# A two-layer conv and attention model with mixture of experts: the modulation weights are taken in six batches instead of three, most of them later

## Chip, cores and metric

One NeuronCore of a Trainium2 chip runs the whole program. The metric is the device time of one execution in microseconds (us). TensorE is called PE, its weight loads PEld, VectorE DVE, ScalarE ACT, GpSimd POOL and SyncE SP, as the profile calls them.

## The reference, cut to what matters

```
for i in range(2):
    # six vectors of 1024 each for latent and for context tokens
    m_lat = split(silu(c)     @ ada_w[i] + ada_b[i], 6)
    m_ctx = split(silu(c_ctx) @ ada_w[i] + ada_b[i], 6)
    h = rms_norm(x) * (1 + m[1]) + m[0]
    y = conv_module(h) if i == 0 else diff_attention(h)
    x = x + m[2] * y
    h2 = rms_norm(x) * (1 + m[4]) + m[3]
    x = x + m[5] * moe(h2)          # 16 experts, top 2 of the best group
return rms_norm(x_latent)
```

There are 256 context and 256 latent tokens of width 1024, all in float32. `ada_w` is 2 x 1024 x 6144, that is 48 MB of weights that meet only two vectors. The conv module is a product to 2048 columns with a gate, a depthwise convolution with 31 taps, a layer norm, SiLU and a product back to 1024. Layer 1 is attention with 8 heads of two score maps each, for the latent tokens alone. Every layer ends in 16 experts with three matrices of 2 MB each (gate, up, down), 96 MB a layer.

## The kernel before, in words

All weights come in pieces of 2 MB and go into eight slots: six of `ring` (0 to 5), the tile `W` (slot 6) and the tile `H` (slot 7). SP issues every weight piece, one after the other, in the order of `SEQ_A`, the experts of layer 0, `SEQ_B`, the experts of layer 1. Before each load it waits until the piece that held the slot was read (`free`, from the table `last_read`). As SP works in order, a load that waits holds back all behind it. The experts' slots follow from `ORDER`: the first eight pieces of a layer (numbered 0 to 7: gate, up and down of expert 0, of expert 1, gate and up of expert 2) take the eight slots in that order, and each later piece takes the slot of a piece that was used up two experts before.

The modulation: `ada_w` has 24 pieces of 1024 x 512, 12 for each layer. `ada_rows(g)` (L655) multiplies one piece into sums of a PSUM bank, with eight matmuls of 32 x 512 (L666) that use the piece as moving operand; the activated `c` and `c_ctx` (`sc`) are the stationary one. The pieces of a batch (`BATCHES`) gather in one bank. When the batch is complete, ACT copies the bank to `adaR` (`ada_rows_copy`, L1090), PE turns it with four small matmuls (`ada_turn`, L670 and L676) and DVE adds the bias into `mod` (`take_mods`, L1346). Before, there are three batches: pieces 0 to 3 at the start (shift and scale of the first norm), 4 to 11 in the first convolution's product, one behind each of its eight column chunks, and 12 to 23 (all of layer 1): three between mean and variance of the layer norm, three between variance and second product, three before the first router, three in the first route.

The work around it, in order: turn x; norm; the conv module's first product (L910, 16 groups of 8 matmuls). The depthwise taps are split: DVE does six column chunks (L1666), ACT and POOL chunks 2 and 4 (ACT multiplies, POOL adds, L562, with two buffers between them) and PE half of chunk 7 by diagonal matrices (L924) that ACT writes after its last product. Then the layer norm (L919, L935), the second product (L947), the norm of the ffn (L683), the router (L694), turned rows written to `token_rows` in DRAM by ACT, the choice on DVE, the ranking on PE (L718 to L723), the list of rows (L729). POOL gathers each expert's rows from `token_rows` (L570), PE turns them (L653), multiplies gate and up (L756), DVE and ACT make the gated product, PE multiplies down (L772), POOL scatters the result to `expert_rows` (L598). When all experts are done (`m.end`), SP loads the results by token (`load_results`, L532), ACT and DVE weight and add them, PE turns them and DVE adds them to X. Layer 1: qkv product (L970, L974), rotary (L984), then the score loop: `PLAN` gives for each of 16 units (head, half) the scores (L993), row maxima and weights on DVE, exponentials on ACT, the turned weights (L653) and for each head the values (L1011). Head factors (L1022) and the output product (L1031) follow, then router and experts as in layer 0 but with 256 tokens and at most 64 rows an expert in one pass (96 in layer 0).

`HELD = 4` makes SP wait before piece 4 of layer 0 until the token rows are written:

```
if l == 0 and n == HELD:
    sp.wait_ge(m.hs_w, 16 * TL[0])
```

Of the kernel before, what the change touches and what calls it, by code (L numbers as in the profile page):

```python
# [92 lines left out]
BATCHES = [(0, 4), (4, ADA_PC), (ADA_PC, DEPTH * ADA_PC)]  # L93


def ada_key(g):
# [96 lines left out]
def build(nc, a, out):  # L193
    with ExitStack() as ctx:
# [79 lines left out]
        adaR = [zrow[:, 0:512], R[:, :], sg[:, 1, :]]  # L274
# [192 lines left out]
        def _(sp):  # L467
# [18 lines left out]
            def experts(l):  # L486
                m = moes[l]

                def load_piece(n):
# [7 lines left out]
                    if l == 0 and n == HELD:  # L497
                        sp.wait_ge(m.hs_w, 16 * TL[0])
# [152 lines left out]
        def _(pe):  # L651
# [3 lines left out]
            def ada_rows(g):  # L655
# [5 lines left out]
                if g == g0 and b == 2:  # L661
                    pe.wait_ge(ada_r, 2)
                for k in range(KC):
                    q = k % QUADS
                    at = 2 * (QW // 2 - 1 - (g - g0))
                    mm = pe.matmul(ps[q * QW:(q + 1) * QW, min(b, 1), :], sc[:, k, at:at + QW], piece(key)[:, k, :],  # L666
                                   start=(g == g0 and k < QUADS), stop=(g == g1 - 1 and k >= QUADS))
                mm.then_inc(ada_p, 1)

            def ada_turn(b):  # L670

                pe.wait_ge(ada_r, b + 1)
                if b == 2:
                    pe.wait_ge(ada_c, 2)
                for q in range(FC):
                    mm = pe.matmul(ps[:, 0 if b else 7, q * QW:(q + 1) * QW], adaR[b][:, q * P:(q + 1) * P], C(C_SEL, QW),  # L676
# [9 lines left out]
            def experts(l):  # L686
# [26 lines left out]
                if l == 0:  # L713
                    for g in range(21, 24):
# [19 lines left out]
                if l == 0:  # L734
                    ada_turn(2)
# [84 lines left out]
                if l == 0:  # L820
                    pe.wait_ge(ada_c, 3)
# [39 lines left out]

                for g in range(KC * T // 2):
# [37 lines left out]
            for j in range(KC):  # L900
# [12 lines left out]
                ada_rows(4 + j)  # L913
# [17 lines left out]
            for g in range(12, 15):  # L931
# [893 lines left out]
```

## Time and profile before

| | us |
|---|---|
| three runs | 1195.3, 1197.85, 1197.91; median 1197.85 |
| the profiled execution, its own time | 1197.75 |
| its span | 1196.0 |
| busy in the span | PE 1013.3, DVE 380.9, ACT 270.2, POOL 174.5 |
| mean granted TensorE clock | 0.922 of 2.4 GHz |
| HBM traffic | 308.61 MB, mean 258 GB/s |

The span runs from the first to the last instruction that the profile holds, and all times in rows are from its start. In a row of the timeline stand the start, the time until the end of the last of the joined instructions, engine, line of the kernel, operation, tiles and count; in brackets the idle time of the engine before it and what ended it. PE does one float32 matmul in several records, so counts there are twice those of the program. The start of the first expert's matmuls (L756) is at 334.5, that of the second layer's at 925.73.

### The profile page before, as it was taken

What the parts mean: (1) busy time and instruction counts of PE and PEld (TensorE: products, weight loads), DVE (VectorE), ACT (ScalarE), POOL (GpSimd) and SP (SyncE); (2) the same over time, 40 slices, a digit from 0 to 9 for tenths busy, and PEclk for the clock granted to TensorE, in tenths of its full rate; (3) what the DMA queues carried; (4) which work ended last, traced back from release to release, by engine and by line L of the source; (5) the groups of instructions that cost most, each with busy time, mean ns of one, the idle gap of its engine ahead of it and who ended that gap; (6) DMA issues with size and microseconds to landing.
All of it is one profiled execution on the core that took longest, in us unless ns stands there. A gap on an engine that the chain in (4) does not pass through costs nothing.

```text
span 1196.0 us, 11997 instructions
## 1 busy us (share of the span) xinstructions
PE 1013.3 (85%) x4600; PEld 484.1 (40%) x4600; DVE 380.9 (32%) x829; ACT 270.2 (23%) x488; POOL 174.5 (15%) x161
## 2 busy tenths in 40 slices
PE   5699998999689999769927999998694998787893
PEld 3244435343444444224314546444483343233333
DVE  2179899312431211011115113327414311011113
ACT  3304554515301111001016002124513010000003
POOL 2005881000121121121110000000001111011000
PEclk9799998999779999889967999999797998889996
DMA  9984635925978999999866212111124799999943
GB/s 323 385 297 142 238 139 211 351 71 225 365 282 335 385 394 406 390 392 399 317 217 258 71 70 97 45 70 71 71 86 167 281 411 405 403 406 408 421 206 110
DMA packets 64661, 308.61 MB, mean 258 GB/s; under 512 B 6424, under 2 KB 6773, under 8 KB 52306
## 3 DMA queue, kind: packets, MB, share of 16 engines
q1 hardware_dynamic: 56192, 290.47, 62.9%
q0 software_dynamic: 6896, 12.86, 3.3%
q10 hardware_dynamic: 1506, 4.36, 0.9%
q8 instruction: 46, 0.75, 0.3%
q14 instruction: 21, 0.17, 0.0%
HBM read 301.31 MB, written 14.73 MB: 264 GB/s over the span
## 4 chain that ended last, share of the span: by engine, by line
PE 59%; DMA 21%; POOL 6%; DVE 5%; ACT 4%; issue 3%; SPq 2%; POOLq 0%; PEldq 0%; DVEq 0%; ACTq 0%
PE ps L756 18%; DMA ring<-in_moe_w_up 16%; PE ps L974 7%; POOL V L562 6%; PE ps L772 6%; PE ps L970 5%; PE ps L947 5%; PE ps L653 4%; PE ps L1031 2%; DVE ps L1666 2%; PE ps L666 2%; SPq L479 2%; DMA ring<-in_ada_w 2%; PE ps L1011 2%; PE ps L683 1%
## 5 line engine op out<-in xcount | busy, mean ns | idle before, releaser
L756 PE MATMUL ps<-ring,UB 128*64 128x512 f32 (+1 forms) x1136 | 273.1, 562 | 41.9 <-DMA ring<-in_moe_w_up 31.3
L756 PEld LDWEIGHTS ps<-ring,UB 128*64 128x64 f32 (+1 forms) x1136 | 92.1, 136 | 168.6 <-issue 159.7
L570 POOL DMA_INDIRECT UB<-token_rows,idx x32 | 32.2, 1005 | 706.7 <-DVE idx L1466 445.3
L1543 DVE COPY V<-ps 128x384 f32<-128x384 f32 (+1 forms) x32 | 15.7, 492 | 374.8 <-PE ps L653 374.8
L1666 DVE SCALAR_TENSOR_TENSOR ps<-UB,cw,ps 128x512 f32<-128x512 f32 (+1 forms) x174 | 117.0, 711 | 3.3
L910 PE MATMUL ps<-H,ring 128*128 128x512 f32 x256 | 115.0, 608 | 1.8 <-ACT H L1117 1.8
L1150 ACT ACTIVATE V<-ps 64x512 f32<-64x512 f32 (+1 forms) x46 | 24.1, 524 | 356.8 <-PE ps L756 356.8
L772 PE MATMUL ps<-ring,V 128*64 128x512 f32 (+1 forms) x544 | 97.0, 535 | 2.5 <-issue 2.0
L974 PE MATMUL ps<-H,ring 128*128 128x256 f32 (+1 forms) x256 | 88.9, 501 | 6.3 <-ACT H L1117 5.2
L562 POOL TENSOR_TENSOR V<-V,zrow 128x512 f32<-128x512 f32 x60 | 76.4, 1273 | 102.5 <-ACT zrow L1211 94.1
L910 PEld LDWEIGHTS ps<-H,ring 128*128 128x128 f32 x256 | 49.1, 194 | 67.1 <-issue 62.5
L598 POOL DMA_INDIRECT expert_rows<-V,wrow x48 | 47.9, 999 | 178.7 <-ACT V L1162 131.6
L756 PE MATMUL ps<-H,UB 128*64 128x512 f32 (+1 forms) x176 | 62.6, 554 | 7.2 <-DMA ring<-in_moe_w_up 7.2
L974 PEld LDWEIGHTS ps<-H,ring 128*128 128x128 f32 x256 | 48.5, 195 | 42.5 <-issue 36.0
L756 PE MATMUL ps<-W,UB 128*64 128x512 f32 (+1 forms) x160 | 62.5, 568 | 3.4 <-DMA ring<-in_moe_w_up 2.3
L653 PE MATMUL ps<-cst,UB 128*128 128x128 f32 x320 | 46.7, 287 | 20.8 <-DMA UB<-token_rows,idx 15.1
L970 PE MATMUL ps<-ring,H 128*128 128x512 f32 x128 | 56.0, 593 | 0.8 <-ACT W L1277 0.8
L947 PE MATMUL ps<-H,ring 128*128 128x512 f32 x128 | 55.2, 593 | 0.0
L653 PEld LDWEIGHTS ps<-cst,UB 128*128 128x128 f32 x320 | 40.7, 187 | 28.5 <-issue 18.5
L772 PEld LDWEIGHTS ps<-ring,V 128*64 128x64 f32 (+1 forms) x544 | 30.9, 128 | 52.6 <-issue 47.6
L1162 ACT COPY V<-ps 128x512 f32<-128x512 f32 x32 | 18.7, 585 | 147.9 <-PE ps L772 147.9
L653 PE MATMUL ps<-cst,W 128*128 128x128 f32 x80 | 16.2, 389 | 42.4 <-DVE W L1613 36.2
(223 smaller groups left out, 1057.7 us busy)
## 6 DMA issues: line engine op xcount, KB each, us to landing
ring<-in_moe_w_up SPq DMA_DIRECT2D x25, 2048.0 KB, 21.2
ring<-in_moe_w_down SPq DMA_DIRECT2D x24, 2048.0 KB, 26.0
ring<-in_moe_w_gate SPq DMA_DIRECT2D x24, 2048.0 KB, 23.0
ring<-in_ada_w SPq DMA_DIRECT2D x20, 2048.0 KB, 15.8
ring<-in_conv_pw_w SPq DMA_DIRECT2D x6, 2048.0 KB, 19.0
ring<-in_diff_w_qkv SPq DMA_DIRECT2D x6, 2048.0 KB, 16.4
W<-in_moe_w_gate SPq DMA_DIRECT2D x5, 2048.0 KB, 26.4
W<-in_ada_w SPq DMA_DIRECT2D x4, 2048.0 KB, 8.3
```

Source lines behind the costliest of these rows:

```text
L562: pool.tensor_tensor(Vt[:, j, :], Vt[:, j, :], tap_tmp[:, n % 2, :], ALU.add).then_inc(tap_s, 1)
L570: pool.indirect_dma_start(hrow[0:M, e % 2, :], None, Hs[:, :], bass.IndirectOffsetOnAxis(ap=idx[0:M, e:e + 1].bitcast(U32), axis=0), bound ...
L598: pool.indirect_dma_start(Yparts[h], bass.IndirectOffsetOnAxis(ap=wrow[:, e, h:h + 1].bitcast(U32), axis=0), y_part(e % 2, h), None, bound ...
L653: return pe.transpose(out, in_, ident[0:n, 0:n])
L756: mm = pe.matmul(dst, hT[:, b, k * P:(k + 1) * P][:, half_rows(h)], w[:, k, c * n:(c + 1) * n], start=(k == 0), stop=(k == KC - 1))
L772: mm = pe.matmul(down_out(h)[c * n:(c + 1) * n, :], eaT[:, k * P:(k + 1) * P][:, half_rows(h)], down[:, k, c * w:(c + 1) * w], start=(k == ...
L910: mm = pe.matmul(ps[:, 3 + 2 * (j % 2) + h, :], w[:, k, (j % 4) * P:(j % 4 + 1) * P], H[:, k, :], start=(k == 0), stop=(k == KC - 1))
L947: mm = pe.matmul(ps[:, 4 + j % 4, :], piece(key)[:, k, (j % 4) * P:(j % 4 + 1) * P], H[:, k, :], start=(k == 0), stop=(k == KC - 1))
L970: mm = pe.matmul(ps[:, bank, :], H[:, k, g * P:(g + 1) * P], piece(key)[:, k, :], start=(k == 0), stop=(k == KC - 1))
L974: mm = pe.matmul(ps[:, bank, c0:NTOK], piece(key)[:, k, g * P:(g + 1) * P], H[:, k, c0:NTOK], start=(k == 0), stop=(k == KC - 1))
L1150: i = act.activation(dst, x, ACT.Silu)
L1666: i = v.scalar_tensor_tensor(dst, src, w, o, ALU.mult, ALU.add)
```

## The change

There are six batches now: 0 to 3, 4 and 5, 6 to 11, 12 to 15, 16 to 21, 22 and 23. Pieces 4 and 5 stand behind the last two chunks of the convolution's product, 6 to 8 and 9 to 11 at the two places of the layer norm, none before the first router or in the first route, 12 to 15 behind the first expert stage while the results load, 16 to 19 in halves behind scores 8 to 15, 20 and 21 ahead of the output product, 22 and 23 in the second route. The turn of the third batch lies in the second product, of the fourth ahead of the results' turns, of the fifth in the output product and of the sixth behind the second row list. The slots are dealt anew, and two holds of SP change: the piece that goes into `H` waits for the written token rows in both layers, and the piece `HELD[l]` (7 in layer 0, 6 in layer 1) waits for the gathers of the first two experts.

```diff
-BATCHES = [(0, 4), (4, ADA_PC), (ADA_PC, DEPTH * ADA_PC)]
+BATCHES = [(0, 4), (4, 6), (6, 12), (12, 16), (16, 22), (22, 24)]
+ROWS_BANK = [0, 1, 1, 1, 7, 1]
+TURN_BANK = [7, 0, 0, 0, 6, 0]
...
-         + [(ada_key(7), 4), (ada_key(8), 5), (ada_key(9), 6), (("pw2", 0, 0), 2), (("pw2", 0, 1), 3)]
-         + [(ada_key(g), slot) for g, slot in zip(range(10, 24), (4, 5, 6, 4, 5, 0, 1, 6, 4, 5, 0, 1, 2, 3))])
-SEQ_B = [(("qkv", 0, n), slot) for n, slot in zip((0, 2, 4, 1, 3, 5), (0, 1, 4, 5, 2, 3))] + [(("wo", 0, 0), 0), (("wo", 0, 1), 1)]
-ORDER = [[6, 4, 5, 0, 7, 1, 2, 3], [4, 5, 2, 3, 6, 0, 1, 7]]
+         + [(("pw2", 0, 0), 2), (("pw2", 0, 1), 3)]
+         + [(ada_key(g), slot) for g, slot in zip(range(7, 12), (4, 5, 0, 1, 6))])
+SEQ_B = ([(ada_key(g), slot) for g, slot in zip(range(12, 16), (4, 0, 1, 2))]
+         + [(("qkv", 0, n), slot) for n, slot in zip((0, 2, 4, 1, 3, 5), (3, 5, 4, 0, 1, 2))]
+         + [(("wo", 0, 0), 3), (("wo", 0, 1), 5)]
+         + [(ada_key(g), slot) for g, slot in zip(range(16, 24), (4, 0, 1, 2, 4, 0, 1, 2))])
+RESULTS_AT = 5
+ORDER = [[4, 5, 0, 1, 6, 2, 3, 7], [6, 4, 0, 3, 5, 7, 1, 2]]
-HELD = 4
+HELD = [7, 6]
...
         PLAN.append(("scores", _u))
+        if _u >= UNITS // 2:
+            PLAN.append(("ada", _u - UNITS // 2))
...
-        adaR = [zrow[:, 0:512], R[:, :], sg[:, 1, :]]
+        adaR = [zrow[:, 0:512], R[:, :], R[:, :], zrow[:, 0:512], sg[:, 1, :], sg[:, 1, :]]
...
-                    if l == 0 and n == HELD:
-                        sp.wait_ge(m.hs_w, 16 * TL[0])
+                    if n < RING + 2 and slot == RING + 1:
+                        sp.wait_ge(m.hs_w, 16 * sum(TL[0:l + 1]))
+                    if n == HELD[l]:
+                        for rows in m.h_in:
+                            sp.wait_ge(rows, 16)
...
             for n, (key, _) in enumerate(SEQ_B):
-                if n == 2:
+                if n == RESULTS_AT:
                     load_results(0)
...
-                if l == 0:
-                    for g in range(21, 24):
+                if l == 1:
+                    for g in range(22, 24):
                         ada_rows(g)
                 pe.wait_ge(m.pair_r, l + 1)
...
                 row_list(0)
-                if l == 0:
-                    ada_turn(2)
+                if l == 1:
+                    ada_turn(5)
...
                 pe.nop().then_inc(m.end, 1)
 
+                if l == 0:
+                    for g in range(12, 16):
+                        ada_rows(g)
+                    ada_turn(3)
...
-                ada_rows(4 + j)
+                if j >= KC - 2:
+                    ada_rows(j - 2)
...
-            for g in range(12, 15):
+            for g in range(6, 9):
                 ada_rows(g)
...
-            for g in range(15, 18):
+            for g in range(9, 12):
                 ada_rows(g)
             for j in range(KC):
                 key = ("pw2", 0, j // 4)
                 landed(pe, key)
+                if j == 2:
+                    ada_turn(2)
...
             norm("ffn0", Vt, 0, 2)
-            for g in range(18, 21):
-                ada_rows(g)
             experts(0)
...
+            def ada_half(i):
+                ada_rows(16 + i // 2, (i % 2) * (KC // 2), (i % 2 + 1) * (KC // 2))
...
+            for g in range(20, 22):
+                ada_rows(g)
             for j in range(KC):
                 key = ("wo", 0, j // 4)
                 landed(pe, key)
+                if j == 1:
+                    ada_turn(4)
+                if j == 2:
+                    pe.wait_ge(ada_c, 5)
```

ACT's `ada_rows_copy` and DVE's `take_mods` move along with the turns.

PE from the norm of the ffn to the first expert's rows, before:

```order
L683 MATMUL ps<-V,cst 128x512 x8
L666 MATMUL ps<-ring,sc 32x512 x24
L694 MATMUL ps<-H,rw 32x512 x8
L653 MATMUL ps<-cst,H 128x128 x8
L710 MATMUL ps<-cst,R 128x16 x4
L653 MATMUL ps<-cst,H 128x128 x24
L666 MATMUL ps<-ring,sc 32x512 x24
L718 MATMUL ps<-pair,cst 128x64
```

The same place in the changed kernel:

```order
L695 MATMUL ps<-V,cst 128x512 x8
L706 MATMUL ps<-H,rw 32x512 x8
L664 MATMUL ps<-cst,H 128x128 x8
L722 MATMUL ps<-cst,R 128x16 x4
L664 MATMUL ps<-cst,H 128x128 x24
L730 MATMUL ps<-pair,cst 128x64
```

The two blocks of three ada pieces (24 matmuls each) are gone from ahead of the router and of the ranking.

SP from the second product's weights to piece 7 of the first experts, before (`conv_pw_w` are the conv module's two products):

```order
L479 DMA ring<-in_conv_pw_w 128x8x512 x2
L479 DMA ring<-in_ada_w 128x8x512 x2
L479 DMA W<-in_ada_w 128x8x512
L479 DMA ring<-in_ada_w 128x8x512 x4
L479 DMA W<-in_ada_w 128x8x512
L479 DMA ring<-in_ada_w 128x8x512 x6
L501 DMA W<-in_moe_w_gate 128x4096
L501 DMA ring<-in_moe_w_up 128x4096
L501 DMA ring<-in_moe_w_down 128x4096
L501 DMA ring<-in_moe_w_gate 128x4096
L501 DMA H<-in_moe_w_up 128x4096
L501 DMA ring<-in_moe_w_down 128x4096
```

The same place in the changed kernel:

```order
L487 DMA ring<-in_conv_pw_w 128x8x512 x4
L487 DMA ring<-in_ada_w 128x8x512 x4
L487 DMA W<-in_ada_w 128x8x512
L512 DMA ring<-in_moe_w_gate 128x4096
L512 DMA ring<-in_moe_w_up 128x4096
L512 DMA ring<-in_moe_w_down 128x4096
L512 DMA ring<-in_moe_w_gate 128x4096
L512 DMA W<-in_moe_w_up 128x4096
L512 DMA ring<-in_moe_w_down 128x4096
L512 DMA ring<-in_moe_w_gate 128x4096
L512 DMA H<-in_moe_w_up 128x4096
```

Nine ada pieces fewer stand between the conv weights and the experts' first piece, and the piece for `H` is now the eighth instead of the fifth.

PE in the score loop from scores 8 (L993, L1009 in the changed kernel), before and then in the changed kernel:

```order
L993 MATMUL ps<-V,UB 128x512 x2
L1011 MATMUL ps<-sg,W 128x256 x4
L653 MATMUL ps<-cst,UB 128x128 x4
L993 MATMUL ps<-V,UB 128x512 x2
L653 MATMUL ps<-cst,UB 128x128 x4
L993 MATMUL ps<-V,UB 128x512 x2
```

```order
L1009 MATMUL ps<-V,UB 128x512 x2
L677 MATMUL ps<-ring,sc 32x512 x4
L1027 MATMUL ps<-sg,W 128x256 x4
L664 MATMUL ps<-cst,UB 128x128 x4
L1009 MATMUL ps<-V,UB 128x512 x2
L677 MATMUL ps<-ring,sc 32x512 x4
```

Half an ada piece, four matmuls, stands behind each pair of score matmuls.

## Rows read from the trace of the kernel before

**Rows 1.** The page, DMA rate in 40 slices of the span.
```profile
GB/s 323 385 297 142 238 139 211 351 71 225 365 282 335 385 394 406 390 392 399 317 217 258 71 70 97 45 70 71 71 86 167 281 411 405 403 406 408 421 206 110
```

**Rows 2.** Timelines of POOL, PE and DVE in the first convolution.
```profile
101.06 84.83 POOL L562 TENSOR_TENSOR V<-V,zrow 128x512 f32<-128x512 f32 x60 [94.07 <-ACT zrow L1211]
...
184.25 16.04 PE L924 MATMUL ps<-UB,H 128*128 128x256 f32 x62 [5.00 <-ACT H L1231]
200.12 0.97 PE L676 MATMUL ps<-cst,R 128*128 128x32 f32 x8
...
145.86 0.75 DVE L1646 SCALAR_TENSOR_TENSOR UB<-ps,colA,sg 128x512 f32<-128x512 f32 x1 [4.88 <-PE ps L910]
```

**Rows 3.** Timeline of PE from the ffn norm to the first expert's rows.
```profile
289.51 5.36 PE L666 MATMUL ps<-ring,sc 128*32 128x512 f32 x48
294.69 7.46 PE L694 MATMUL ps<-H,rw 128*32 128x512 f32 x16
...
306.66 5.36 PE L666 MATMUL ps<-ring,sc 128*32 128x512 f32 x48
311.95 0.43 PE L718 MATMUL ps<-pair,cst 128*128 128x64 f32 x2
...
331.86 1.94 PE L653 MATMUL ps<-cst,UB 128*128 128x128 f32 x8 [11.01 <-DMA UB<-token_rows,idx]
```

**Rows 4.** ACT and DVE beside it; PE and its clock (seventh column) behind the third norm.
```profile
293.08 7.97 ACT L1117 ACTIVATE H<-H,mod,modA 128x256 f32<-128x256 f32 x16 [0.83 <-DVE H L1344]
...
311.19 0.22 DVE L1430 TENSOR_TENSOR pair<-oh 128x64 f32<-128x64 f32 x1
...
648.26 5.64 PE L974 MATMUL ps<-H,ring 128*128 128x256 f32 x12 [4.79 <-ACT H L1117]
...
648.00:652.00 4.00, 3.74 (x8) 2.00 (x8) 3.90 (x10) 4.00 (x10) 0.00 (x0) 0.50 0.03 8
```

**Rows 5.** The chain of waits, the first gather of each layer.
```profile
320.21 11.51 DMA UB<-token_rows,idx
...
920.25 2.89 DMA UB<-token_rows,idx
```

**Rows 6.** Timeline of SP, pieces 7 and 8 of the first experts.
```profile
316.07 0.66 SPq L501 DMA_DIRECT2D ring<-in_moe_w_up  x1
347.66 0.33 SPq L501 DMA_DIRECT2D W<-in_moe_w_down  x1
```

**Rows 7.** SP, the chain, line L598's landings (min, median, max) and PE behind the first experts.
```profile
561.70 0.38 SPq L501 DMA_DIRECT2D ring<-in_moe_w_down  x1
...
608.32 2.29 DMA expert_rows<-V,wrow
...
DMA to landing us min/median/max: 2.3/9.0/11.3
...
625.91 1.97 PE L653 MATMUL ps<-cst,W 128*128 128x128 f32 x8 [20.20 <-DVE W L1613]
```

**Rows 8.** PE in the score loop, start of L1031 in the chain, clock in two windows.
```profile
823.66 1.99 PE L1011 MATMUL ps<-zrow,W 128*128 128x256 f32 x8 [1.01 <-ACT zrow L1294]
845.57 3.78 PE L1011 MATMUL ps<-sg,W 128*128 128x256 f32 x8 [2.10 <-ACT sg L1294]
...
864.74 29.55 PE ps L1031 x128
...
848.00:856.00 8.00, 6.09 (x19) 4.36 (x18) 1.89 (x5) 2.73 (x5) 0.00 (x0) 0.50 0.00 0
864.00:868.00 4.00, 3.26 (x8) 2.66 (x9) 2.58 (x4) 1.37 (x3) 0.00 (x0) 0.62 0.02 4
```

**Rows 9.** Layer 1: PE's ranking, SP's piece 8, the chain's last wait for weights.
```profile
914.01 0.63 PE L718 MATMUL ps<-pair,cst 128*128 128x32 f32 x2 [5.88 <-DVE pair L1430]
...
934.88 0.33 SPq L501 DMA_DIRECT2D ring<-in_moe_w_down  x1
...
1125.01 23.54 DMA ring<-in_moe_w_up
```

More of the change, by code:

```diff
@@ L653, in turn, with ada_rows @@
                 return pe.transpose(out, in_, ident[0:n, 0:n])
-            def ada_rows(g):
+            def ada_rows(g, first=0, end=KC):
                 b = [g >= i for i, _ in BATCHES].count(True) - 1
@@ L660, in ada_rows @@
                 landed(pe, key)
-                if g == g0 and b == 2:
-                    pe.wait_ge(ada_r, 2)
-                for k in range(KC):
+                if g == g0 and b >= 2 and first == 0:
+                    pe.wait_ge(ada_r, b)
+                for k in range(first, end):
                     q = k % QUADS
                     at = 2 * (QW // 2 - 1 - (g - g0))
-                    mm = pe.matmul(ps[q * QW:(q + 1) * QW, min(b, 1), :], sc[:, k, at:at + QW], piece(key)[:, k, :],
+                    mm = pe.matmul(ps[q * QW:(q + 1) * QW, ROWS_BANK[b], :], sc[:, k, at:at + QW], piece(key)[:, k, :],
                                    start=(g == g0 and k < QUADS), stop=(g == g1 - 1 and k >= QUADS))
-                mm.then_inc(ada_p, 1)
+                if end == KC:
+                    mm.then_inc(ada_p, 1)
             def ada_turn(b):
                 pe.wait_ge(ada_r, b + 1)
-                if b == 2:
-                    pe.wait_ge(ada_c, 2)
+                if b >= 2:
+                    pe.wait_ge(ada_c, b)
                 for q in range(FC):
-                    mm = pe.matmul(ps[:, 0 if b else 7, q * QW:(q + 1) * QW], adaR[b][:, q * P:(q + 1) * P], C(C_SEL, QW),
+                    mm = pe.matmul(ps[:, TURN_BANK[b], q * QW:(q + 1) * QW], adaR[b][:, q * P:(q + 1) * P], C(C_SEL, QW),
                                    start=True, stop=True)
@@ L1013, in values @@
                 mm.then_inc(o_p, 1)
-            parts = {"product": product, "rotate": rotate, "scores": scores, "weights": weights, "values": values}
+            def ada_half(i):
+                ada_rows(16 + i // 2, (i % 2) * (KC // 2), (i % 2 + 1) * (KC // 2))
+            parts = {"product": product, "rotate": rotate, "scores": scores, "weights": weights, "values": values,
+                     "ada": ada_half}
             for part, n in PLAN:
@@ L1091, in ada_rows_copy @@
                 act.wait_ge(ada_p, BATCHES[b][1])
-                act.copy(adaR[b], ps[:, min(b, 1), :]).then_inc(ada_r, 1)
+                if b >= 3:
+                    act.wait_ge(ada_t, b)
+                act.copy(adaR[b], ps[:, ROWS_BANK[b], :]).then_inc(ada_r, 1)
             def squares(c0, ready):
@@ L1137, in experts @@
                 table(SILU)
-                if l == 0:
-                    ada_rows_copy(2)
+                if l == 1:
+                    ada_rows_copy(5)
                 act.wait_ge(m.num_r, l + 1)
@@ L1180, in experts @@
                     act.nop()
+                if l == 0:
+                    ada_rows_copy(3)
                 for t in range(T):
@@ L1256, in _ @@
             take_factor("ffn0", 2, 0)
+            act.wait_ge(modA_r, 3)
             modulate("ffn0", 0, 1, 0)
@@ L1351, in take_mods @@
                 v.wait_ge(ada_t, b + 1)
-                sums = ps[:, 0 if b else 7, 0:FC * QW].rearrange("p (q n s) -> p n q s", q=FC, s=2)[:, 0:n]
+                sums = ps[:, TURN_BANK[b], 0:FC * QW].rearrange("p (q n s) -> p n q s", q=FC, s=2)[:, 0:n]
                 bias = colA[:, A_ADA + l * MODC + a0:A_ADA + l * MODC + a1].rearrange("p (n q) -> p n q", q=FC)
@@ L1466, in experts @@
                 v.tensor_scalar(idx[:, :], list_out(0), float(FAR), None, ALU.add).then_inc(m.idx_r, 1)
-                if l == 0:
-                    take_mods(2)
+                if l == 1:
+                    take_mods(5)
                 for h in range(NH):
@@ L1608, in experts @@
                     v.nop()
+                if l == 0:
+                    take_mods(3)
                 for t in range(T):
@@ L1698, in _ @@
             take_mods(1)
-            link(gain(0, 1))
             v.tensor_tensor(gb2[:, :, :], mod[0][:, 2 * KC:3 * KC, :],
@@ L1713, in _ @@
             for j in range(KC):
+                if j == 2:
+                    take_mods(2)
+                    gain(0, 1).then_inc(modA_r, 1)
                 v.wait_ge(pw2_t, j + 1)
@@ L1721, in _ @@
             chunk_done(v, n_h, "ffn0", KC - 1)
-            link(gain(1, 0))
-            gain(1, 1).then_inc(modB_r, 1)
+            gain(1, 0).then_inc(modB_r, 1)
             v.wait_ge(moes[0].mix_x, 2 * KC)
@@ L1782, in _ @@
                 v.scalar_tensor_tensor(o, o, subg[:, 0:1], r, ALU.mult, ALU.mult).then_inc(o_n, 1)
+            take_mods(4)
+            gain(1, 1).then_inc(modB_r, 1)
             for j in range(KC):
```

6 lines of the change are left out of this document (4 added, 2 removed).

## Prediction

> **What bounds the kernel now.** I read the page first. Its bytes per slice show two stretches near 400 GB/s, the two expert stages, and little in attention, 45 to 97 GB/s in slices 22 to 29 (counted from 0) [rows 1]. The modulation weights (24 pieces of 2 MB, "ada" below) all load before the first expert stage. So the change can gain in two ways: it takes loads from a place where something waits for the DMA engines, and it takes TensorE (PE) work from places where PE is what others wait for. I then read, stage by stage, what ends last.
>
> In the first convolution it is neither. The 60 additions of POOL are one block of 84.83 us without a hole, started by a product that follows DVE's third gated chunk, and behind them stands the PE block L924, which sat idle 5.00 us waiting for ACT [rows 2]. PE with its eight ada pieces is not the last there. In the layer norm and in attention PE and the vector engines alternate. In the first route the longest single wait of the kernel stands: PE waits 11.01 us for gathered token rows [rows 3]. In the expert stages PE and the weight stream share the bound, and the end of the second one is a landing of weights [rows 9].
>
> The profiled execution took 1197.75 us (span 1196.0), 0.1 us under the median of the three runs, so the sum below is against 1197.75 and stands for the median too. About 0.3% (3.6 us) is what a measurement of this kernel can tell from no change.
>
> **Part by part.**
>
> *Convolution: 0.* Eight pieces become two, at the last two chunks. A piece is 1.8 us of PE (5.36 us for three [rows 3]), so PE ends 6 x 1.8 = 11 us earlier. One DVE wait of 4.88 us for PE goes [rows 2], so DVE's chain ends earlier too. But POOL's block begins behind DVE's work on chunk 2, in which DVE has no wait, and L924 waits for the products which run in step with POOL. Cover gone: none of it was on the path; late next is the same block. PE now idles some 16 us before L924. Its 16.04 us already hold a start after 5.00 us of idleness; whether a longer one costs more no row shows, so I take 0 and bound it by -0.5 and +1.
>
> *Layer norm and second product: +1.0.* Both places still hold three pieces. The turn of the third batch (four matmuls, 0.97 us for the same at L676 [rows 2]) is new among the L947 matmuls, where PE has no idle time: +1.0. ACT's copy and DVE's sums fit beside 55 us of PE.
>
> *Before and in the first route: +2.3.* The pieces before the router filled PE from 289.51 to 294.69. ACT's scaled chunks start at 293.08 and end at 301.05 [rows 4], so the router can't end before 302.0, and it ended at 302.15 [rows 3]: taking 5.3 us of PE out gives 0.2 us at most. Against it stands the clock. After 4.79 us of idleness ahead of the third norm's products (L974) PE was granted 0.50, 1.2 GHz, in 648 to 652 [rows 4]. The same 4.6 us of idleness is new here. With some 4.9 us at half clock PE does 2.45 us less work; 294.1 + 7.3 + 2.45 = 303.8, so +1.7. Likewise the three pieces in the route ended at 311.95 where the pair was ready at 311.4 (-0.5), but the ranking matmuls then start at half clock, as in layer 1, where two records of L718 take 0.63 us against 0.43 [rows 3, 9]. The whole ranking is 1.5 us, twice that at half clock throughout, so I take +1.2. Together +2.3; bounds -0.7 (clock stays up) and +3.5. The Trainium skill ("TensorE: Matmul & The Clock Gate", the section on what is actually happening) has half rate as the default state and activity as what releases it. By that rule taking filler matmuls out of a wait is no pure gain, and the rows on either side of this wait agree.
>
> *The first gather: -8.3.* This is the main term. Before, SyncE (SP) put four weight pieces, 8 MB, on the queue within 2 us, the last at 316.07 [rows 6], just ahead of the gather of the first expert's rows, which took 11.51 us at 320.21. In layer 1 the same gather, with no weights in flight, took 2.89 us [rows 5]. After the change, pieces 0 to 6 have slots that come free in the layer norm and the second product, so they land by 290, and piece 7 is held until both gathers have landed. 96 rows instead of 64: I take 3.2 us, so -8.3. Nothing is late next: the hidden-row copies on DVE are ready by 323 and piece 8 waits for PE's first expert anyway (347.66 [rows 6]), when all eight slots are full in both orders. So the stage starts 8.3 us earlier and is as long as before. Bounds 0 and -8.6. The Trainium skill ("DMA: Bandwidth & Descriptors", "Issuing engines are not separate DMA queues") has DMAs of SP, ACT and POOL interleave on the same 16 engines; the pair 11.51 and 2.89 agrees with it.
>
> *End of the first expert stage: +1.5.* Four ada pieces follow the last expert piece (issued 561.70 [rows 7]) at once, and one qkv piece comes behind. At 2 MB and 400 GB/s a piece takes 5.2 us. The last expert piece lands near 584, the last ada piece (its slot comes free near 593.5) near 604 and the qkv piece near 610, where before the queue had run dry. The last write of expert rows took 2.29 us alone; such writes take 9.0 in the median [rows 7]. The queue drains 1 to 2 us after that write starts at 608.32: +1.5, bounds 0 and +6.5. PE then does 4 pieces, about 9.5 us with a cold start, inside the 20.20 us in which it waits for the results [rows 7]; the turn, ACT's copy and DVE's sums end about when the first results land. Hidden; without that cover up to +2.
>
> *Attention: -1.7.* Eight half pieces (0.9 us each) stand behind scores 8 to 15. PE waits 1.01 us for ACT there [rows 8]; they fit, just: +0.3 in all. Where the clock fell (0.50 in 848 to 856) the last values (L1011) take 3.78 us instead of 1.99. Half a piece more just ahead keeps it up for the first of these: -1.8. The pieces 20 and 21 run while ACT makes the head factors, and the output product at 864.74, which began at a mean of 0.62 [rows 8], starts warm: -1.2. A turn of 1.0 us lies in that product. Sum -1.7; bounds -5 and +7.
>
> *Second route: -0.8.* Pieces 22 and 23 fill most of PE's 5.88 us of idleness; ranking at full clock then saves 0.8. Their turn lies in the gather's wait.
>
> *Second expert stage: +0.7.* Before, piece 8 was issued at 934.88 with all eight slots full, and the last "up" piece landed at 1125.01 + 23.54 = 1148.55 [rows 9]: 39 landings, 5.48 us each, DMA all the way. Now pieces 6 and 7 are held until the gathers land (about 924.5 by rows 5). 924.5 + 41 x 5.48 = 1149.2, so +0.7. Before, four pieces were prefetched inside attention; now none is, but the engines idle enough between 862 and 925 to load the first six.
>
> Sum: 1.0 + 2.3 - 8.3 + 1.5 - 1.7 - 0.8 + 0.7 = -5.3, so **1192.4 us**. Own range, 1189 to 1196.
>
> **Rivals.**
> 1. *The gather's gain isn't there.* What else differs between the layers (96 rows instead of 64) makes it slow, or the time is waited out later in the weight stream. For it: most of the stage runs near 400 GB/s. Against: piece 8 is released by PE, not by DMA. Sum without the term: 1200.7; half of it, 1196.5.
> 2. *The half pieces lengthen the score loop.* PE's waits there are shorter than a half piece plus a switch of weights. 8 x 0.9 = +7.2 instead of +0.3: 1199.3. Against: the wait is over 1 us.
> 3. *The second weight stream starts too late* (the slower side). Only if pieces 6 and 7 land before the first expert's gate and up end do they cost nothing. 934.88 - 924.5 = 10.4 us of room stands against 2 x 5.48 = 11.0 of loads, right at the point that decides. If the room isn't used, because the gathers land late or the early pieces back up behind the output product's slots, both lie in the bound stream: +11.0 instead of +0.7, 1202.7.
> 4. *The clock stays up* at both places where PE is given or loses a filler: the router's +1.7 goes and attention's tail gives 4.3 instead of 1.8. 1192.4 - 4.2 = 1188.2. The Trainium skill's rule on activity (the page on the clock named above) allows this as much as the forecast.
>
> **How the numbers follow.** Forecast 0.52, rival 1 0.15, rival 2 0.08, rival 3 0.12, rival 4 0.13. The range 1187.0 to 1200.5 takes in the forecast, rivals 1 (to its edge) and 2 and most of 4; it leaves out rival 3. Faster by over 0.3% (below 1194.2): most of the forecast, 0.47, rival 4, 0.13, a little of rival 1, 0.02: 0.62. Within 0.3%: 0.26. Slower, nearly all rival 3: 0.12.
>
> **What would show it.** The convolution: L924's successor starts at 184 to 185 with some 16 us of idleness ahead. The router line ends near 304 and the first gather lands in about 3 us; the first expert's first matmul stands near 328 instead of 334.5. The results stage loses 1 to 2 us. In the score loop the values stay 7.3 us apart. The output product begins near 857. The last "up" landing is some 225 us behind the second layer's gathers. Wrong it would be if the first expert stage, measured from its first matmul to its last, grew by what the gather gave.

## The result, and the profile after

The changed kernel takes 1200.84 us in the median of 20 runs, against 1195.75 us in 20 runs of the kernel before on the same chip: ratio 1.0036, 95% interval 1.0025 to 1.0046. It is slower by 0.36%, where 1192.4 us and "faster" were forecast. The forecast of -5.3 us started from 1197.75 us, 2.0 us above this median of the kernel before; against it the change was to take some 1190.5 us. The profiled execution took 1199.14 us (span 1197.5), 1.4 us more than the one before. A second series of the same kernel on another chip (12 runs) gave 1.0010, 0.9988 to 1.0033.

The page, DMA rate in 40 slices of the change. Counted from 0, slices 4, 6, 9 and 10 carry much less than before (by slice 10 seven expert pieces are there and SP waits), and slices 27 to 29, in attention, carry modulation pieces:

```profile
GB/s 324 385 180 140 1 231 52 418 71 70 119 210 366 390 399 402 401 395 403 383 270 342 71 70 83 59 70 211 248 195 187 404 408 406 407 405 400 423 200 109
```

Timelines of POOL and PE of the change, from the first convolution to the first expert. They answer to [rows 2 to 4]:

```profile
99.47 84.86 POOL L573 TENSOR_TENSOR V<-V,zrow 128x512 f32<-128x512 f32 x60 [92.49 <-ACT zrow L1241]
...
182.69 15.34 PE L940 MATMUL ps<-UB,H 128*128 128x256 f32 x62 [17.33 <-ACT H L1261]
...
293.01 7.83 PE L706 MATMUL ps<-H,rw 128*32 128x512 f32 x16 [4.79 <-ACT H L1145]
...
310.18 0.69 PE L730 MATMUL ps<-pair,cst 128*128 128x64 f32 x2 [4.74 <-DVE pair L1464]
...
324.39 1.94 PE L664 MATMUL ps<-cst,UB 128*128 128x128 f32 x8 [5.78 <-DMA UB<-token_rows,idx]
327.03 13.59 PE L768 MATMUL ps<-ring,UB 128*64 128x512 f32 x96 [0.70 <-issue]
```

The reader is to see the 17.33 us of idleness in which the moved pieces used to run, ahead of a block that starts no later for it; the router (L706), slowed to half clock yet ending at 300.8 where it ended at 302.15; and the first gathered rows on PE at 324.39, 7.5 us earlier.

The chain of waits of the change, at the first gather, at the end of the first expert stage and at the two last waits of layer 1. It answers to [rows 5, 7, 9]:

```profile
319.71 4.55 DMA UB<-token_rows,idx
...
605.42 5.29 DMA expert_rows<-V,wrow
...
611.04 3.58 PEldq L851
...
614.76 0.34 SPq L543
...
619.66 9.46 DMA H<-expert_rows
...
920.11 2.95 DMA UB<-token_rows,idx
...
1129.66 20.38 DMA H<-in_moe_w_up
```

The gather takes 4.55 instead of 11.51 us. But the last write of expert rows starts only 2.9 us earlier (605.42 against 608.32) and takes 5.29 instead of 2.29 us, and behind it stands a row that the forecast didn't have: 3.58 us at L851, the branch with which PE's sequencer jumps over layer 0's overflow loop. SP's loads of the results wait for PE's end there. The same branch in the chain of the kernel before:

```profile
610.94 0.42 PEldq L840
```

By the time SP loads the results, all that the gather gave is gone.

### The profile page after: what moved, and what is told of

Read it like the earlier page. It is cut to its first block, busy times and chain, and to the rows that moved or that the text cites. A ratio compares the mean times of both kernels' runs of the same rounds, so it can differ in the third digit from the quotient of the medians.

```text
span 1197.5 us, 12069 instructions
## 1 busy us (share of the span) xinstructions
PE 1017.8 (85%) x4624; PEld 488.1 (41%) x4624; DVE 381.2 (32%) x832; ACT 271.8 (23%) x491; POOL 174.3 (15%) x161
## 4 chain that ended last, share of the span: by engine, by line
PE 58%; DMA 22%; POOL 6%; DVE 5%; ACT 3%; issue 2%; SPq 2%; PEldq 0%; POOLq 0%; DVEq 0%; ACTq 0%
PE ps L768 18%; DMA ring<-in_moe_w_up 11%; PE ps L990 7%; POOL V L573 6%; DMA H<-in_moe_w_up 6%; PE ps L784 5%; PE ps L965 5%; PE ps L986 5%; PE ps L664 4%; PE ps L1057 2%; DVE ps L1702 2%; PE ps L677 2%; DMA ring<-in_ada_w 2%; SPq L487 2%; PE ps L1027 2%
## 5 line engine op out<-in xcount | busy, mean ns | idle before, releaser
L925 PE MATMUL ps<-H,ring 128*128 128x512 f32 x256 | 112.0, 600 | 1.8 <-ACT H L1145 1.8
L768 PE MATMUL ps<-W,UB 128*64 128x512 f32 (+1 forms) x192 | 68.4, 550 | 4.4 <-DMA ring<-in_moe_w_up 3.9
L677 PE MATMUL ps<-ring,sc 128*32 128x512 f32 x352 | 47.0, 663 | 21.4 <-issue 12.1
L965 PE MATMUL ps<-H,ring 128*128 128x512 f32 x128 | 55.4, 594 | 0.0
L1241 ACT ACTIVATE zrow<-UB,cw 128x512 f32<-128x512 f32 x60 | 43.2, 722 | 36.9 <-POOL V L573 36.9
```

The lines of the kernel that those rows point to most:

```text
L677: mm = pe.matmul(ps[q * QW:(q + 1) * QW, ROWS_BANK[b], :], sc[:, k, at:at + QW], piece(key)[:, k, :], start=(g == g0 and k < QUADS), stop= ...
L768: mm = pe.matmul(dst, hT[:, b, k * P:(k + 1) * P][:, half_rows(h)], w[:, k, c * n:(c + 1) * n], start=(k == 0), stop=(k == KC - 1))
L925: mm = pe.matmul(ps[:, 3 + 2 * (j % 2) + h, :], w[:, k, (j % 4) * P:(j % 4 + 1) * P], H[:, k, :], start=(k == 0), stop=(k == KC - 1))
L965: mm = pe.matmul(ps[:, 4 + j % 4, :], piece(key)[:, k, (j % 4) * P:(j % 4 + 1) * P], H[:, k, :], start=(k == 0), stop=(k == KC - 1))
L1241: act.activation(tap_tmp[:, n % 2, :].rearrange("p (s t) -> p s t", s=2), src, ACT.Copy, scale=w).then_inc(tap_m, 1)
```

## Experiments

One execution scatters: POOL's block starts between 96.8 and 101.9 us in the seventeen traces, whose programs up to there hardly differ, and the granted clock falls at other places. Most kernels have a single trace. So stages are compared below from one event to the next, with means over all traces that share the stage. Ratios are to the kernel before on the same chip.

**1. The wait on the gathers alone.** The kernel before, its held piece of layer 0 waiting for the gathers as well:

```diff
                     if l == 0 and n == HELD:
                         sp.wait_ge(m.hs_w, 16 * TL[0])
+                        for rows in m.h_in:
+                            sp.wait_ge(rows, 16)
```

> The kernel before with one thing of the change: SP holds pieces 4 to 7 of layer 0 until both first gathers have landed (issued near 324 instead of 314.7). Theory A (the gather was slow because 8 MB of weights stood ahead of it, and what the changed kernel lost again lies in its other parts): the first gather takes 3 to 5 us instead of 11.5, the first expert starts near 327, the last write of expert rows stays at 2.3 us, and the whole is 5 to 8 us faster than before, near 1189. Rival B (an earlier start is waited out in the weight stream of the first expert stage, as the bytes set its end): the first expert starts near 327, but its last matmul stays within 2 us of 605.7 and the time within 0.2% of before.

Ratio 0.9987, 0.9967 to 1.0006. The chain of waits of this kernel:

```profile
317.46 4.33 DMA UB<-token_rows,idx
...
603.83 2.29 DMA expert_rows<-V,wrow
...
606.45 0.42 PEldq L842
```

Two added waits give the gather's whole gain (4.33 us for 11.51), without a piece moved, and the write stays at 2.3 us, as theory A had it. The 5 to 8 us in the whole did not come: the ratio lies within rival B's 0.2% and can't be told from 1. From the first expert's first matmul (324.56) to the write's start it is 279.3 us, against 273.8 before: 5.5 us of the gain are given back inside the stage, in this pair of traces.

**2. The branch.** The change with PE's program longer by 128 empty instructions ahead of the loop:

```diff
+            for _ in range(128):
+                pe.nop().then_inc(shift, 1)
             pe.wait_ge(pw1_g, KC)
```

> The changed kernel with 128 idle instructions on PE in the 17 us in which it waits for ACT's diagonals, which moves all later PE code by 128 instructions and so gives the branch over the overflow loop behind the first experts the same place in a block of 256 as in the kernel before. Theory A (the 3.58 us at PE's branch L851 behind the first experts is a fetch of code that was not there yet, and its place in the block decides): L851 takes under 0.6 us, and the results load 3 us earlier; the time is 2 to 3 us under the changed kernel's 1200.8. Rival B (the fetch is slow because weights load meanwhile, or it is chance): L851 still takes 3 to 4 us and the time stays at 1200.8.

Ratio 1.0013, 0.9991 to 1.0036. The branch took 0.42 us, as theory A had it. The 128 instructions took 19.6 us here, in a wait of 17, so some 0.6 us of the gain is paid back. The counterpart puts them into the kernel before, and nothing else:

```diff
+            filler(56)
...
+                if l == 0:
+                    filler(48)
                 pe.wait_ge(m.num_r, l + 1)
                 rows(0)
...
+            filler(24)
             pe.wait_ge(pw1_g, KC)
```

> The kernel before, with 128 empty instructions on PE ahead of the first overflow loop, in three waits of PE (56 at the start, 48 in the wait for the gathered rows, 24 before the diagonal matmuls); nothing else. If the 3.58 us at the branch come from where its target lies in PE's program, the branch of the kernel before goes from 0.42 to about 3.6 us here, and the time rises by 1 to 3 us: ratio 1.001 to 1.003. Rival: the stall belongs to what the queue carries there in the change (loads of modulation pieces right behind the write). Then the branch stays at 0.42 and the ratio at 1.000.

Ratio 1.0038, 1.0022 to 1.0053: slower, by more than the expected 1.001 to 1.003, though the interval reaches into it. The chain of waits of this kernel:

```profile
607.19 2.29 DMA expert_rows<-V,wrow
...
609.81 3.68 PEldq L849
```

The write is short as before and no modulation piece is on the queue, and the branch takes 3.68 us. So the stall comes from where the branch lies in PE's program, not from what the change moves on the DMA queues. The DMA queues of the change in 611.0 to 614.7 us, during the branch:

```profile
DMA packets 2, 0.02 MB, mean 7 GB/s; under 512 B 0, under 2 KB 0, under 8 KB 0
q8 instruction: 1, 0.02, 2.2%
q14 instruction: 1, 0.01, 0.9%
```

A queue that carries instructions, q8, fetches one block of 16 KB, which I take to be PE's; the other packet is a smaller one of another instruction queue, and no weights or rows move. In all seventeen traces a block on q8 starts 1.0 to 1.5 us behind the start of this branch: inside it in the eight that have the stall, when it is over in the nine others. The Trainium skill ("Runtime: NRT & Kernel Launch", "Instruction fetch mechanics") says that a taken branch to a target outside the blocks at hand forces a fetch before execution goes on; the traces agree, with 3.5 to 3.8 us in the eight that have the stall and 0.33 to 0.42 us in the nine that don't. Last, the change with the 128 instructions where PE idles (56 at its start, 72 before the diagonal matmuls):

> The change with the shift of PE's program alone, its 128 empty instructions in places where PE idles (56 at the start, 72 before the diagonal matmuls, against 128 in the second place in e2_shift128, where they took 19.6 us). Theory: the branch over layer 0's overflow loop takes 0.4 us, the write of expert rows still 5 us; the time is 2 to 4 us under the change's, ratio to before 0.999 to 1.001. Rival (the 3 us only move into the wait for the results): as the change, 1.002 to 1.004.

Ratio 0.9990, 0.9971 to 1.0009, branch 0.42 us. From the end of the write to the landing of the last results it is 19.0 us in the mean of seven traces with the stall and 16.6 us in eight without: of some 3.2 us at the branch 2.4 reach the next stage.

**3. The last write of expert rows.**

```diff
-RESULTS_AT = 5
+RESULTS_AT = 4
```

> The changed kernel with RESULTS_AT = 4: the first qkv piece is issued behind the loads of the results instead of ahead of the last writes of expert rows. Theory A (the last write took 5.29 us instead of 2.29 because that piece was on the queue): the write takes 2.3 to 3.5 us, the results start 2 to 3 us earlier, the time is 1.5 to 3 us under the changed kernel's. Rival B (the four modulation pieces ahead of it are enough to keep the engines busy until 608): the write stays at 4 to 5.3 us and the time is unchanged within 1 us.

Ratio 0.9997, 0.9974 to 1.0020; theory A came out at the write. The chain of waits of this kernel:

```profile
602.31 2.27 DMA expert_rows<-V,wrow
...
604.91 3.66 PEldq L851
```

One qkv piece fewer is on the queue (SP issued it at 595.74 in the change, behind four modulation pieces), and the write is back at 2.27 us. In seven traces with the change's order it took 4.8 to 5.7, mean 5.2 us. With the branch mended too:

> The change with two parts: PE's program lengthened by 128 empty instructions ahead of the first overflow loop (56 at the start, 72 before the diagonal matmuls, places where PE idles 8.7 and 17 us), and the first experts' results loaded one weight piece earlier (place 4 instead of 5). Theory (both costs are real and add up): the branch over layer 0's overflow loop takes about 0.4 us instead of 3.58, the last write of expert rows 2.3 us instead of 5.3, the results land 4 to 6 us earlier against the first expert's start than in the change, and the ratio to the kernel before is near 0.996 to 0.998 (1.0036 less 0.0023 less 0.0039 as measured one by one), some 1192 us. Rival A: both only move the time in which PE waits for the results, so the second adds nothing to the first: ratio 0.9997. Rival B: both are scatter between builds: ratio 1.003.

Ratio 0.9981, 0.9966 to 0.9996; write 2.28, branch 0.42 us. The last results land 297.0 us behind the first expert's start, 302.1 in the change. The two costs are real and add up; what is left of the change is a gain of 0.2%, just short of the 0.2 to 0.4% expected.

**4. No wait on the gathers,** in either layer of the change:

```diff
-                    if n == HELD[l]:
-                        for rows in m.h_in:
-                            sp.wait_ge(rows, 16)
```

> The changed kernel without the hold on pieces 7 (layer 0) and 6 (layer 1): they are issued as soon as slot and token rows allow. Theory A (the second weight stream is bytes from its first held piece on, so releasing pieces 6 and 7 some 10 us earlier ends it earlier): layer 1's last landing comes 1.5 to 10 us earlier relative to the second gathers, the first gather of layer 0 with one piece of 2 MB beside it takes 5 to 8 us instead of 4.55; net 0 to 6 us under the changed kernel. Rival B (layer 1's gather pays for it): its gather of 2.95 us grows to 6 us or more, and the net is zero or slower.

Ratio 1.0055, 1.0032 to 1.0079. The chain's first gathers of the two layers:

```profile
320.72 4.70 DMA UB<-token_rows,idx
...
921.76 7.79 DMA UB<-token_rows,idx
```

In layer 0 the wait does nothing: SP issued piece 7 at 313.37, alone and 7.4 us ahead of the gather. There the gain comes from the order, in which only one piece is left to load. In layer 1, where two pieces are left, the gather takes 4.8 us more without the wait. The weights loaded earlier give some of it back: from the gather's start to the last write of expert rows it is 251.1 us, against 248.6 with the wait. So rival B came out, and theory A's net gain did not.

**5. Where the first expert stage gives back.** The change, the first expert held back by repeated copies on DVE:

```diff
+                if l == 0:
+                    v.wait_ge(m.h_t, 2)
+                    for _ in range(6):
+                        for h in range(2):
+                            link(rows_copy(0, h))
                 rows(0)
```

> The change, with 12 repeated copies of the first expert's turned rows on DVE in layer 0 (the same values, about 7 us), so that the first expert's gate and up start some 7 us later, where they stood before the change, while the weight stream starts as in the change. Theory (the first expert stage is held by the weight stream for most of its length, so most of the gather's gain is waited out in it): the last down product starts only 0 to 3 us later than in the change, set against the landing of the first rows, and the total is up by at most 3 us (ratio to before 1.004 to 1.006). Rival (PE bounds the stage, and what the change lost in it was its half clock at the start): the whole 7 us reach the last down product: ratio 1.009 to 1.010.

Ratio 1.0099, 1.0066 to 1.0132 (6 runs). The timeline of PE, then the chain:

```profile
323.73 1.94 PE L664 MATMUL ps<-cst,UB 128*128 128x128 f32 x8 [5.86 <-DMA UB<-token_rows,idx]
333.94 13.23 PE L768 MATMUL ps<-ring,UB 128*64 128x512 f32 x96 [8.26 <-issue]
```
```profile
608.86 5.66 DMA expert_rows<-V,wrow
```

Both expectations miss. The first expert starts 7.6 us late, and the stage from there to the write is 274.9 us, 2.5 shorter than in the change (277.4 in the mean of nine traces with its order, 274.9 to 279.1). So 5.1 of 7.6 us reach the end. Not most of a later start is hidden, as I had it, but at most about a third; one trace at the edge of the scatter tells no more, and the total, nearer to the rival's number, is more than the trace explains. That the start decides and not the order of the pieces, twelve traces with the early start say (274.9 to 279.3 us, the kernels of the old order with a wait among them) against three with the late one (273.8 to 274.9). To see whether the third is waiting for weights, I took those waits away in both kernels:

```diff
-                    sp.dma_start(slot_tile(slot), expert_srcs(l, e)[k]).then_inc(w_in[slot], 16)
+                    half = slice(0, FE * KC // 2) if l == 0 and n >= 8 else slice(0, FE * KC)
+                    sp.dma_start(slot_tile(slot)[:, half], expert_srcs(l, e)[k][:, half]).then_inc(w_in[slot], 16)
```

> The change, but in the first expert stage every weight piece from the ninth on loads only half of its columns (half the bytes), so that no weight is late there; the other half of the products uses what lies in the slot, and all results behind layer 0's experts are others. Read is the first expert stage alone, from the first expert's first matmul to the start of the last write of expert rows: 277.6 us in the mean of four traces of the change, 274.3 in two of the kernel before. Theory (the longer stage is weight waits: the stream gives back what the gather gave): with half the bytes the stage takes 255 to 262 us and is equally long, within 1 us, here and in the kernel before with the same cut. Rival (the clock after PE's waits): it stays 2 to 4 us longer than in the kernel before with the same cut.

> The kernel before with the same cut of the bytes in layer 0. Theory: as long, within 1 us, as the change with the cut; the gather still takes 11 us here. Rival: 2 to 4 us shorter than the change with the cut.

Chain of the change with half the bytes, then of the kernel before with half the bytes:

```profile
326.95 12.37 PE ps L769 x96
...
580.50 2.28 DMA expert_rows<-V,wrow
```
```profile
333.20 13.30 PE ps L757 x96
...
586.50 2.29 DMA expert_rows<-V,wrow
```

The stages are 253.55 and 253.30 us, a little under the expected 255 to 262. Without weight waits they are equally long in this pair, and a start 6.25 us earlier arrives as 6.0 us at the end; with them the difference is 3.1 us (277.4 against 274.3 in the mean of two traces). The list of PE's waits in the stage, for the change and the kernel before at full bytes:

```profile
PE ps L768 <- DMA ring<-in_moe_w_up: 9.1, 3, 5.6
PE ps L768 <- DMA H<-in_moe_w_up: 6.9, 1, 6.9
```
```profile
PE ps L756 <- DMA ring<-in_moe_w_up: 16.7, 4, 7.5
PE ps L756 <- DMA H<-in_moe_w_up: 0.9, 1, 0.9
```

16.0 and 17.6 us, so the longer stage doesn't show as more waiting in this pair. Nor does it over all traces: PE's waits for weights in the stage sum to 17.7 us in the mean of the nine and 17.6 in the two, while the same matmuls keep PE busy for 249.3 us against 246.3. So nearly all of the 3.1 us is PE at work for longer. Part of that lies ahead of the first wait for weights. From the first expert's start to the second's it is 21.4 us in five of ten traces with the change's order, its first one among them, 18.2 to 18.4 in the other five, and 19.2 in the two of the old order. PE and its granted clock (seventh column) in 340 to 356 us, in that first trace:

```profile
340.00:356.00 16.00, 14.54 (x76) 8.77 (x70) 3.12 (x7) 0.75 (x2) 0.98 (x1) 0.68 0.72 280
```

In the kernel before the clock is 0.91 there. In the mean this part makes 0.5 of the 3.1 us. The other 2.7 lie behind the second expert's start, and with half the bytes 1.2 us of them are left (235.1 against 233.9 us). The two stages come out equal because this trace of the change is of the quick kind ahead of it (18.5 us against 19.4). So late weights carry a part of the 3.1 us, as the theory had it, and not all of it; the rival isn't ruled out, and why PE runs slower behind an early start these runs don't tell.

**6. The start of the second weight stream.** The change with the mends of 2 and 3, and the held pieces waiting for the first gather only:

```diff
-                        for rows in m.h_in:
-                            sp.wait_ge(rows, 16)
+                        sp.wait_ge(m.h_in[0], 16)
```

> The change with the shift of PE's program and the earlier results, and with the held weight pieces waiting for the first gathered rows only, not for both gathers, in both layers. If the second expert stage is bound by its weight stream from the held pieces on, as its evenly spaced landings say, pieces 6 and 7 leave SP 1.5 us earlier and the last up piece lands 1.5 us earlier against the first gather; the second gather may take 1 or 2 us longer, which nobody waits for. Ratio to the kernel before 0.9965 to 0.998. Rival: the stream's start isn't what decides (PE releases its next pieces), or the weights run into the tail of the first gather: no change against 0.9981.

Ratio 0.9925, 0.9898 to 0.9953, from 6 runs. SP's timeline, first with the wait on both gathers (the third experiment's last kernel; its first gather landed at 915.64), then with this edit (landed at 914.77):

```profile
917.22 0.33 SPq L513 DMA_DIRECT2D ring<-in_moe_w_gate  x1
```
```profile
914.84 0.33 SPq L512 DMA_DIRECT2D ring<-in_moe_w_gate  x1
```

The same edit in the kernel of the first experiment, the change with this edit alone, and the sum once more:

> The kernel before with its held piece in layer 0 waiting for the first gathered rows too (e1_hold_only waited for both gathers). The first gather takes 4.3 us instead of 11.5, weights start 1.5 us earlier than in e1_hold_only, and the first expert stage is up to 1.5 us shorter than there: ratio 0.997 to 0.9985. Rival: as e1_hold_only, 0.9987, since the stage's end is set by waits all along it.

> The change with one edit: the held weight pieces wait for the first gather alone. If e11_first_gather_hold was 0.9925 because of this edit (5.6 parts in a thousand under e5_shift_results4, 6.7 us), this kernel is at 0.996 to 0.998. If the edit is worth the 1.5 us of the weight stream that e11's trace shows, it is at 1.001 to 1.002, the last write of layer 1's expert rows starting 247.4 us behind its first gather's start (248.7 in four traces of the change), and the rest of e11's gain was scatter of its six runs.

> e11_first_gather_hold once more, on the chip of the other two. Sum of the parts measured one by one: the change 1.003, less 3.2 us at the branch, 3 us at the write of expert rows (of which 1 to 2 reach the results) and 1.5 us in layer 1's weight stream: 1193 to 1194.5 us, ratio 0.996 to 0.998. If it is under 0.994 again, a further gain of the edit has to be looked for, and its trace shows where.

Ratios 0.9956 (0.9933 to 0.9979), 1.0008 (0.9989 to 1.0026) and 0.9962 (0.9943 to 0.9981). From the first gather's start to the write of layer 1's last expert rows it is 248.6 us in the mean of seven traces with the change's wait, 247.3 us with the edit (three traces), 247.3 us in four traces with the order of before. So the edit is worth the 1.3 us that the change had lost there. The rest of 0.9925 did not come again in twelve runs, and I take it for the scatter of six. The last kernel, at 1193.28 us and 0.9962, is faster than the kernel before and than the change. So is the kernel before with one wait more (0.9956), which moves no modulation piece at all; but it was measured once, against the same runs of the kernel before as the 0.9925, and came out under its expected 0.997.

**7. The change once more,** as a measure of scatter:

> The changed kernel itself once more, as the measure for the others on the same chip and for what differs from one execution to the next. All theories: ratio 1.003 to 1.005; the branch of layer 0 takes 3.5 to 3.6 us, the last write of expert rows 5 us, the first gather 4.5 us. What differs by more than 1 us from the first trace of it is scatter: I expect that of the start of POOL's block and of the clock's stretches at half rate alone.

Ratio 1.0010, 0.9988 to 1.0033: under the expected 1.003, though its interval reaches it. Branch 3.79, write 4.84 and gather 4.34 us are close to the expected 3.6, 5 and 4.5; POOL's block, the first expert and the last write (603.63) came 0.9 to 1.8 us earlier than in the first trace, and the whole still took 1202.7 us.

## Why the prediction was wrong

By its own steps, first what was forecast, then the difference of the means over the traces at full bytes.

| stretch | forecast | measured |
|---|---|---|
| start of POOL's block to PE's first gathered rows (layer norm, route, gather) | -5.0 | -5.5 |
| first expert stage, first matmul to last write | 0 | +3.1 |
| last write of expert rows | +1.5 | +2.9 |
| write to results landed (the branch) | none | +2.4 |
| results to the second layer's first gather (attention, second route) | -2.5 | -2.4 |
| second expert stage, first gather to last write | +0.7 | +1.3 |
| last write to the end | none | +1.5 |
| sum | -5.3 | +3.3 |

POOL's block starts at 99.4 us in the mean of the four traces of the old order and of the eleven of the new. The sum, +3.3, lies between the two series of the change, 1.0010 (1.2 us) and 1.0036 (4.3 us), and within the interval of the second (3.0 to 5.5 us). Its last row isn't shown to be the change's doing. Behind the last write the eleven traces take 28.7 to 33.3 us and the four 28.9 to 29.6; in three of the eleven the last product ran at a granted clock of 0.50 and took 6.6 us instead of 3.5 to 3.9, and so it did in the old order with half the bytes. Without that row the sum is +1.8.

Right were the convolution (0), the turn in the layer norm (0.9 for 1.0) and the second route (-1.0 for -0.8). The gather was mis-sized: 4.3 to 4.7 us in the change, 11.0 to 11.5 with the old order, so -6.8 for -8.3; the 96 rows cost more than the 0.3 us allowed.

At the router the step on the clock failed. The clock did fall to half:

```profile
292.00:298.00 6.00, 4.99 (x11) 1.07 (x12) 3.90 (x7) 6.00 (x13) 0.00 (x0) 0.50 0.00 0
```

but the router's 16 matmuls wait for one chunk of ACT after another (16 chunks in 7.97 us, as in [rows 4]), and half clock only fills these gaps: 7.83 us against 7.46, from a start 0.3 us earlier. The +1.7 was a full price for work that was paced by another engine; it came out as +0.1, which made good the gather's shortfall. The ranking behind it came as forecast (+0.8 for +0.7).

In attention the sum came out (-1.4 for -1.7) with other terms. From the results to the last four values it got 1.0 us longer (0.3 were allowed for the half pieces). The first of the two slow values took 1.99 us, as forecast, in five of eleven traces and 2.4 to 3.7 in the others, where three of four traces of the old order have 3.78; the step between the two fell from 7.4 to 6.1 us. The output product with the turn in it took 28.8 us instead of 29.6 (-0.8 for -0.2). The half pieces did hide: values stayed 7.3 us apart, so rival 2 was wrong.

Three steps made the sign. "So the stage starts 8.3 us earlier and is as long as before": the piece behind the first expert is indeed released by PE, but the stage got 3.1 us longer, less than the half of the gain that rival 1's second case named. These 3.1 us stand as slower work of PE and not as longer waits, a part of them gone when no weight is late; what links them to the earlier start stays open. The +1.5 for the write was mis-sized, 2.9: with one qkv piece fewer it was back at 2.3. And no step asked what adding or taking instructions on PE does to the branch behind the experts, so that the forecast has nothing for it where the traces have +2.4. With the second stage's +1.3 for +0.7 (the wait on both gathers lets the stream start 1.5 us after the rows that matter) they turn -5.3 into +1.8, before the last row. Rival 3 itself did not happen: pieces 6 and 7 went into their room, and the stream started at 924.6 as forecast.

## What to carry to other kernels

Ahead of an expert's first gather, count the weight pieces already on the queue; holding them with a wait costs two lines and gave 7 us at the gather, which the new order of the whole prefetch did not better. Of these 7 us the whole kernel kept 1.6 us with the wait on both gathers (ratio 0.9987, not clear of 1) and 5.3 us with the wait on the first (0.9956). A gain at the head of a stage that shares its bound with a stream is priced by both ends of the stage, not by who releases the next piece. Where the stage comes out longer, compare the engine's busy time as well as its waits, over several traces: here the waits were equal and the matmuls slower. A taken branch over a long body cost 0.4 or 3.6 us here, depending on where it fell in the program: after any edit that changes an engine's instruction count, look at the branch rows of that engine.

## What the runs showed of the hardware

The branch over the same loop body costs 0.33 to 0.42 us or 3.5 to 3.8 us, by its place in PE's program alone: 128 instructions more took the stall out of the changed kernel and put it into the kernel before. A 16 KB fetch on an instruction queue falls inside the long branch and behind the short one. An empty PE instruction that raises a semaphore takes 0.15 us in a row of 128. A write of expert rows that takes 2.3 us alone takes 5.2 with one 2 MB piece beside it. A gather of 96 rows takes 4.2 to 4.7 us with no weights loading and 11.0 to 11.5 behind four pieces; one of 64 rows 2.8 to 3.0 us, and 7.8 with three pieces issued 6 to 7 us before it. Where an engine's work is handed to PE in chunks of 0.5 us, PE at half clock lost 0.4 us in a block of 7.5.
